# Top-k selection of sparse attention, interleaved by a generator with the stick-breaking stage

**Trace summary.** How to read it: one execution, slowest core, us unless ns; L and a number is a source line. 1 busy time by engine, 2 the same in 40 slices (tenths; PEclk the granted TensorE clock), 3 DMA queues, 4 the chain that set the end, 5 groups by cost and what they waited for, 6 DMA issues and landing times.

```text
span 6935.1 us, 91542 instructions; the slowest of 8 cores (6901.0 to 6935.1 us)
## 1 busy us (share of the span) xinstructions
PE 5321.7 (77%) x26824; PEld 2635.2 (38%) x26824; DVE 2380.5 (34%) x3202; ACT 2683.6 (39%) x5007; POOL 663.8 (10%) x818
## 2 busy tenths in 40 slices
PE   4995999766666669998988895737774468887883
PEld 2764667422222211213222333425442245554331
DVE  3113111122222207888467644021112355554001
ACT  2102001188888856666666664611101022221000
POOL 0010011100000011100000000012210112221110
PEclk7997999899999965556566667868897689999996
DMA  5554555700010020001021102335563267676884
GB/s 125 79 81 122 79 80 71 102 15 15 15 28 15 1 65 10 7 1 38 1 45 31 42 15 63 108 60 54 52 86 60 25 97 67 65 67 61 100 104 126
DMA packets 867585, 394.53 MB, mean 57 GB/s; under 512 B 705182, under 2 KB 849182, under 8 KB 863348
## 3 DMA queue, kind: packets, MB, share of 16 engines
q0 software_dynamic: 611456, 178.03, 26.2%
q1 hardware_dynamic: 255648, 210.64, 10.3%
HBM read 495.23 MB, written 69.24 MB: 81 GB/s over the span
## 4 chain that ended last, share of the span: by engine, by line
PE 57%; DMA 17%; ACT 10%; DVE 8%; issue 7%; POOL 1%; ACTq 0%; DVEq 0%; SPq 0%; POOLq 0%
PE pg L263 47%; ACT arena L266 10%; PE po L263 10%; DMA arena<-w_up 6%; DVE arena L601 3%; DVE arena L293 2%; DMA arena<-w_in 2%; DMA arena<-xw 2%; DMA arena<-w_proj_sb 2%; DMA arena<-w_proj_dsa 1%; DMA arena<-X3S 1%; DMA arena<-w_out 1%; POOL arena L559 1%; DMA arena<-w_co 1%; DMA arena<-w_ckv 1%
## 5 line engine op out<-in xcount | busy, mean ns | idle before, releaser
L263 PE MATMUL pg<-arena 128*128 128x342 bf16 (+4 forms) x24624 | 4669.7, 335 | 1235.4 <-ACT arena L266 656.5
L263 PEld LDWEIGHTS pg<-arena 128*128 128x128 bf16 (+1 forms) x24624 | 2445.8, 101 | 3320.9 <-issue 2133.8
L266 ACT ACTIVATE arena<-pg 128x342 bf16<-128x342 f32 (+4 forms) x2131 | 889.6, 446 | 1887.7 <-PE pg L263 1876.7
L266 ACT ACTIVATE arena<-pg,arena 128x512 bf16<-128x512 f32 (+4 forms) x1852 | 1157.5, 629 | 1116.9 <-PE pg L263 1098.2
L263 PE MATMUL po<-arena 128*128 128x512 bf16 (+2 forms) x1933 | 966.3, 511 | 140.6 <-POOL arena L559 83.3
L266 ACT ACTIVATE arena<-arena 128x342 bf16<-128x342 f32 (+5 forms) x869 | 610.9, 704 | 927.5 <-DVE arena L904 423.0
L601 DVE TENSOR_SCALAR_CACHE_REDUCE arena<-arena 128x4096 bf16<-128x4096 f32 (+3 forms) x216 | 928.8, 4300 | 27.3 <-DVE arena L607 2.0
L263 PEld LDWEIGHTS po<-arena 128*128 128x128 bf16 (+1 forms) x1933 | 206.7, 112 | 723.6 <-issue 655.6
L463 DVE TENSOR_TENSOR arena<-arena 128x342 bf16<-128x342 bf16 x664 | 223.1, 336 | 614.2 <-ACT arena L266 592.3
L277 DVE CAST arena<-pg 128x256 bf16<-128x256 f32 (+1 forms) x199 | 102.7, 517 | 846.5 <-PE pg L263 846.5
L293 DVE SCALAR_TENSOR_TENSOR arena<-arena 128x256 bf16<-128x256 f32 (+1 forms) x416 | 214.4, 515 | 481.5 <-ACT arena L266 431.9
(11 more groups left out here) (47 smaller groups left out, 956.7 us busy)
## 6 DMA issues: line engine op xcount, KB each, us to landing
arena<-w_up POOLq DMA_DIRECT2D x192, 256.0 KB, 5.0
arena<-w_in POOLq DMA_DIRECT2D x180, 256.0 KB, 4.8
arena<-xw SPq DMA_DIRECT2D x16, 2048.0 KB, 10.5
arena<-w_down POOLq DMA_DIRECT2D x64, 384.0 KB, 6.9
KT<-arena SPq DMA_DIRECT2D x128, 128.0 KB, 2.7
arena<-w_in POOLq DMA_DIRECT2D x32, 512.0 KB, 7.6
VS<-arena SPq DMA_DIRECT2D x256, 64.0 KB, 1.5
arena<-KT SPq DMA_DIRECT2D x16, 1024.0 KB, 5.1
```

Of the source, the lines that this page charges most:

```text
L263: return fw.op(pe, lambda e: e.matmul(out, lhsT, rhs, start=start, stop=stop), reads, writes)
L266: return fw.op(act, lambda e: e.activation(out, in_, func, **kw), reads, writes)
```

**Starting point.**

| | us |
|---|---|
| time before, median of 3 (lowest, highest) | 7081.0 (6936.4, 7102.7) |
| time of the profiled execution itself | 6936.4 |
| its span, slowest core (all cores) | 6935.1 (6901.0 to 6935.1) |
| TensorE busy | 5321.7 (77%) |
| ScalarE busy | 2683.6 (39%) |
| VectorE busy | 2380.5 (34%) |
| GpSimd busy | 663.8 (10%) |
| stick-breaking stage, in the trace | about 1,366 to 2,463 |
| sparse stage, in the trace | 2,463 to 4,476 |

**Task.**

```python
def stick_breaking_attention(q, k, v):
...
    def block(args):
        q_blk, bi = args
        qpos = bi * QBLOCK + jnp.arange(QBLOCK)
        z = jnp.einsum('bqhd,bshd->bhqs', q_blk.astype(jnp.float32), kf) * scale
        before = kpos[None, :] < qpos[:, None]
        log_keep = jnp.where(before, jax.nn.log_sigmoid(-z), 0.0)
        log_between = lax.cumsum(log_keep, axis=3, reverse=True) - log_keep
        weights = jnp.where(before, jnp.exp(jax.nn.log_sigmoid(z) + log_between), 0.0)
        return jnp.einsum('bhqs,bshd->bqhd', weights.astype(v.dtype), v)
...
def dsa_sparse_attention(q, k, v, q_idx, k_idx, w_idx, rel_bias):
...
        visible = k_chunk[None, :] <= q_chunk[:, None]
        dots = jnp.einsum('bqhi,bsi->bqhs', qib.astype(jnp.float32), k_idx_f) * IDX_DIM ** -0.5
        score = jnp.einsum('bqh,bqhs->bqs', wb.astype(jnp.float32) * IDX_HEADS ** -0.5,
                           jax.nn.relu(dots))
        score = jnp.where(visible[None], score, -jnp.inf)
        _, sel = lax.top_k(score, top)
...
        logits = jnp.where(sel_ok[:, None], logits, -jnp.inf)
        p = jax.nn.softmax(logits, axis=-1)
        return jnp.einsum('bhqk,bqkhd->bqhd', p.astype(v.dtype), v_sel)
```

**Patch.** All selection work (scores, bisection, transposes) moves out of the sparse stage into a generator, which the stick-breaking loop advances by about 1.7 steps after each block ("pump"), so that it is through at 97% of the blocks. The finished masks of a segment are stored to DRAM (on ScalarE's DMA queue) and loaded again in the sparse stage, which now holds nothing but the 24 heads. In the stick-breaking stage the running sum and the mask products move from VectorE to GpSimd; the sixteen diagonal sign matrices of a tile (dg) move from GpSimd to VectorE. The accumulators in PSUM change places: stick-breaking output goes to pg4/pg5, scores keep po0/po1, and the sparse heads get two accumulators for each of their two sums.

```diff
--- before.py
+++ after.py
-        for q in ("sp", "pool"):
-            self.dsems[q] = [[mk(f"d_{q}{i}"), 0] for i in range(n_dsem)]
-        self.dma_i = {"sp": 0, "pool": 0}
+        for q in ("sp", "pool", "act"):
+            self.dsems[q] = [[mk(f"d_{q}{i}"), 0] for i in range(n_dsem if q != "act" else 4)]
+        self.dma_i = {"sp": 0, "pool": 0, "act": 0}
...
+    SELS = [nc.dram_tensor(f"SELS{i}", [128, 32, 342], BF16, kind=skind).ap() for i in range(3)]
...
+            qixb = [sbt(c2, f"qix{i}", [128, 8, 342], BF16) for i in range(2)]
+            ckt, rckt = sbt(c2, "ckt", [128, NIT], F32)
+            fw.dma(ckt, ckv_d, writes=[rckt])
+            accs2 = [sbt(c2, f"dacc{i}", [128, 4096], F32) for i in range(2)]
...
+            selT, rselT = sbt(c2, "selTs", [128, 32, 342], BF16)
...
+            def sel_gen():
+                tiles = [(s_, m_) for s_ in range(3) for m_ in range(3)]
+
+                def part1(s, m):
+                    i0, n, tau_min, nblk, nks = geom(s)
+                    W = 512 * nks
+                    a, nq = TILE_GEOM[m]
+                    qt = s * 3 + m
+                    iq = i0 + a
+                    qix, rqix = qixb[s % 2]
+                    if m == 0:
+                        for hp in range(8):
+                            fw.dma(qix[:, hp, 0:n], QT[2][hp, :, i0:i0 + n], writes=[rqix])
+                    acc, racc = accs2[qt % 2]
+                    selq, rselq = selqb[qt % 2]
+                    dm, rdm = dm16b[qt % 2]
+                    fw.dma(dm[0:nq, 0:W], dmask[iq:iq + nq, 0:W], writes=[rdm], q="pool")
+                    dg, rdg = dgb[qt % 2]
+                    for hh in range(16):
+                        fw.op(dve, lambda e: e.tensor_scalar(dg[0:nq, hh, 0:nq], ident[0:nq, 0:nq], wsgn[0:nq, qt, hh:hh + 1], None, op0=ALU.mult),
+                              [rcm, rwsgn], [rdg])
+                    seq = [(ks, hh) for ks in range(nks) for hh in range(16)]
+                    rr = {}
+
+                    def iA(i):
+                        ks, hh = seq[i]
+                        hp, half = hh // 2, hh % 2
+                        p, rp = next_ps()
+                        mm(p[0:nq, 0:512], qix[64 * half:64 * half + 64, hp, a:a + nq],
+                           kix[64 * half:64 * half + 64, 512 * ks:512 * ks + 512], True, True, [rqix, rkix], [rp])
+                        r_, rr_ = rb_[i % 4]
+                        actf(r_[0:nq, :], p[0:nq, 0:512], AF.Relu, [rp, rwabs], [rr_], scale=wabs[0:nq, qt, hh:hh + 1])
+                        rr[i] = (r_, rr_)
+
+                    def iB(i):
+                        ks, hh = seq[i]
+                        r_, rr_ = rr.pop(i)
+                        psc, rpsc = pO[ks % 2]
+                        mm(psc[0:nq, 0:512], dg[0:nq, hh, 0:nq], r_[0:nq, :], hh == 0, False, [rdg, rr_], [rpsc])
+                        if hh == 15:
+                            mm(psc[0:nq, 0:512], ident[0:nq, 0:nq], dm[0:nq, 512 * ks:512 * ks + 512], False, True, [rcm, rdm], [rpsc])
+                            actf(acc[0:nq, 512 * ks:512 * ks + 512], psc[0:nq, 0:512], AF.Copy, [rpsc], [racc])
+
+                    ns = len(seq)
+                    iA(0)
+                    iA(1)
+                    for i in range(ns):
+                        if i + 2 < ns:
+                            iA(i + 2)
+                        iB(i)
+                        yield
+                    fw.op(dve, lambda e: e.tensor_reduce(sm[0:nq, 0:1], acc[0:nq, 0:W], axis=AX.X, op=ALU.max), [racc], [rsm])
...
+                    for it in range(NIT):
+                        fw.op(dve, lambda e: e.tensor_scalar(selq[0:nq, 0:W], acc[0:nq, 0:W], sm[0:nq, 4:5], 0.0,
+                                                             op0=ALU.is_gt, op1=ALU.add, accum_out=sm[0:nq, 5:6]),
+                              [racc, rsm], [rselq, rsm])
+                        off = -0.5 if it < NIT - 1 else -1.0
+                        fw.op(dve, lambda e: e.tensor_scalar(sm[0:nq, 6:7], sm[0:nq, 5:6], 256.0, off,
+                                                             op0=ALU.is_ge, op1=ALU.add), [rsm], [rsm])
+                        fw.op(dve, lambda e: e.scalar_tensor_tensor(sm[0:nq, 4:5], sm[0:nq, 6:7], wall[0:nq, it:it + 1], sm[0:nq, 4:5],
+                                                                    op0=ALU.mult, op1=ALU.add), [rsm, rwall], [rsm])
+                    fw.op(dve, lambda e: e.tensor_scalar(selq[0:nq, 0:W], acc[0:nq, 0:W], sm[0:nq, 4:5], None, op0=ALU.is_gt),
+                          [racc, rsm], [rselq])
+
+                def part2(s, m):
+                    i0, n, tau_min, nblk, nks = geom(s)
+                    a, nq = TILE_GEOM[m]
+                    selq, rselq = selqb[(s * 3 + m) % 2]
+                    for b0 in range(0, nblk, 4):
+                        nb_ = min(4, nblk - b0)
+                        for j in range(nb_):
+                            b = b0 + j
+                            fw.op(pe, lambda e: e.transpose(pT[:, 128 * j:128 * j + nq], selq[0:nq, 128 * b:128 * b + 128], ident[0:nq, 0:nq]),
+                                  [rselq, rcm], [rpT])
+                        src = pT[:, 0:128 * nb_].rearrange("p (j q) -> p j q", q=128)[:, :, 0:nq]
+                        actf(selT[:, b0:b0 + nb_, a:a + nq], src, AF.Identity, [rpT, rcst], [rselT], scale=30000.0, bias=cst[:, 2:3])
+                        yield
+                    if m == 2:
+                        fw.dma(SELS[s][:, 0:nblk, 0:n], selT[:, 0:nblk, 0:n], reads=[rselT], writes=[rSEL[s]], q="act")
+
+                yield from part1(*tiles[0])
+                for i, (s_, m_) in enumerate(tiles):
+                    if i + 1 < len(tiles):
+                        yield from part1(*tiles[i + 1])
+                    yield from part2(s_, m_)
+
+            selg = sel_gen()
+            sel_steps = 0
+            for s_ in range(3):
+                _, _, _, nblk_, nks_ = geom(s_)
+                sel_steps += 3 * (nks_ * 16 + (nblk_ + 3) // 4)
+            sb_blocks = 8 * sum((OWN0 + i0 + n - 2) // 128 + 1 for (i0, n) in QS)
+            pump_state = [0, 0]
+
+            def pump():
+                pump_state[1] += 1
+                target = min(sel_steps, (sel_steps * pump_state[1] * 100) // (sb_blocks * 97) + 2)
+                while pump_state[0] < target:
+                    try:
+                        next(selg)
+                    except StopIteration:
+                        pump_state[0] = 1 << 30
+                        return
+                    pump_state[0] += 1
+
...
-                    po, rpo = pO[(h * 3 + s) % 2]
+                    po, rpo = (pgen4, pgen5)[(h * 3 + s) % 2]
...
-                            fw.op(dve, lambda e: e.tensor_tensor(spm[:, 0:n], sp_[:, 0:n], m_, op=ALU.mult), [rsp, rsbm], [rspm])
+                            fw.op(pool, lambda e: e.tensor_tensor(spm[:, 0:n], sp_[:, 0:n], m_, op=ALU.mult), [rsp, rsbm], [rspm])
...
-                            fw.op(dve, lambda e: e.tensor_tensor(an[:, 0:n], ap_[:, 0:n], sprev[:, 0:n], op=ALU.add), [rap, rsprev], [ran])
+                            fw.op(pool, lambda e: e.tensor_tensor(an[:, 0:n], ap_[:, 0:n], sprev[:, 0:n], op=ALU.add), [rap, rsprev], [ran])
...
-                            fw.op(dve, lambda e: e.tensor_tensor(wm[:, 0:n], w_[:, 0:n], m_, op=ALU.mult), [rw_, rsbm], [rwm])
+                            fw.op(pool, lambda e: e.tensor_tensor(wm[:, 0:n], w_[:, 0:n], m_, op=ALU.mult), [rw_, rsbm], [rwm])
...
                         stage2b(blocks[k], k)
+                        pump()
                     evac(o_sb[:, h, i0:i0 + n], po[:, 0:n], [rpo], [ro_sb])
+            for _ in selg:
+                pass
...
-        LS.top = L_kix
+        LS.top = L_consts
...
-                for hh in range(16):
-                    fw.op(pool, lambda e: e.tensor_scalar(dg[0:nq, hh, 0:nq], ident[0:nq, 0:nq], wsgn[0:nq, qt, hh:hh + 1], None, op0=ALU.mult),
-                          [rcm, rwsgn], [rdg])
...
-                po, rpo = pgen4
-                pd, rpd = pgen5
+                po, rpo = pO[hc % 2]
+                pd, rpd = (pgen4, pgen5)[hc % 2]
...
-            tiles = [(s_, m_) for s_ in range(3) for m_ in range(3)]
-            heads_after = [[0, 1, 2], [3, 4, 5], [6, 7]]
-            emit_qix(0)
-            emit_tile(0, 0)
-            for i, (s_, m_) in enumerate(tiles):
-                if i + 1 < len(tiles):
-                    sn, mn_ = tiles[i + 1]
-                    if mn_ == 0:
-                        emit_qix(sn)
-                    emit_tile(sn, mn_)
-                emit_tile2(s_, m_)
-                if s_ >= 1:
-                    for h in heads_after[m_]:
-                        emit_head(s_ - 1, h)
-            for h in range(8):
-                emit_head(2, h)
+            for s in range(3):
+                _, n_, _, nblk_, _ = geom(s)
+                st_, rst_ = selTb[s % 2]
```

(79 more changed lines are left out.)

**After the run.** Slower: a run takes 9.8% more time than it did.

| | before | after |
|---|---|---|
| median of the timed runs, us (lowest to highest) | 7102.7 (6927.6 to 7238.3, 13 runs) | 7669.6 (7580.2 to 7890.8, 12 runs) |
| ratio after / before | | 1.098, 95% interval 1.088 to 1.107 |
| span of the profiled execution, us | 6935.1 | 7579.1 |
| stick-breaking stage (after: with all selection), in that trace | 1,366 to 2,463: 1,097 | 1,366 to 4,607: 3,241 |
| sparse stage | 2,463 to 4,476: 2,013 | 4,607 to 5,132: 525 |

Every ratio in this document is of fast runs alone, since in the other runs some of the cores show a lower clock and the time is some per cent longer; the medians in the table take in both, and their own ratio is 1.080.

What follows compares the result with a forecast made beforehand. The prediction had TensorE, and stick-breaking behind it, waiting on VectorE's searches: 6,935 - 1,480 (sparse stage) + (2,100 - 1,095) (mixed stage) + 1,140 (waits) = 7,600 us. It predicted 7,610 us, range 7,400 to 7,840.

Steps and rivals of the forecast that it cites:

- Its mechanism: Mixed stage: next tile's sign diagonals stand behind VectorE's search; TensorE waits, stick-breaking behind it; nine waits, 1,140 us.
- Waits: Mixed stage: TensorE waits nine times behind VectorE's search, last transposes included, about 127 us each, 1,140 us.
- the 13 us of work between: Mixed stage: TensorE's work before it needs the next diagonals, about 5 blocks or 13 us.
- eight generator steps: Mixed stage: TensorE needs the next tile's diagonals after only eight generator steps, about 5 blocks or 13 us.
- Work of the mixed stage: Stick-breaking with 1,104 score steps moved in: 2,100 us taken, against about 1,095 us before.
- a stage bound by ScalarE: Mixed stage: 1,890 us of ScalarE work at 94% busy, 2,010 us, if TensorE keeps clock 0.91.
- one bound by TensorE at half clock: Mixed stage at clock 0.50: 1,104 score steps of 1.05 us plus 3,560 block matmuls of 0.3 us, about 2,250 us.
- Sparse stage: Only 24 heads left: matmuls 475 us plus some 55 us loading bias and selection, 530 us, a gain of 1,480 us.
- Adds on GpSimd: Adds moved to GpSimd, at most 0.9 us each, fit beside the other work.
- The sum: Whole kernel: 6,935 - 1,480 + (2,100 - 1,095) + 1,140 = 7,600 us.
- The way to the other side: Mixed stage: diagonals do not hold TensorE, searches hide wholly, about 6,430 us; faster by over 2% given 0.06.

**Why the prediction was right.**

The forecast was 7,610 us, slower, within 7,400 to 7,840; the measured median is 7,669.6 us against 7,102.7 before (ratio 1.098, interval 1.088 to 1.107). Its mechanism held, and the main cause is the one it named: the change put the sixteen sign diagonals of the next score tile behind the bisection search in VectorE's order, and TensorE, which runs its own instructions in order too, stood at the first matmul that needs them, with all of stick-breaking behind it. In the trace after, TensorE waits eight times, 1,029.7 us, for the diagonals, and once, 129.9 us, for the last search.

- Waits. Nine of about 127 us, 1,140 us, were forecast from the length of a search (130 to 140 us) less the 13 us of work between; 1,159.6 us were measured. The forecast erred in two small things: the diagonals themselves take 4 to 6 us after the search, which makes each wait longer, and it took eight generator steps for every wait, while the first has none before it (131.4 us, where the next two, behind searches of the same width, are 118.6 and 118.1 us).
- Work of the mixed stage. 2,100 us was taken as a compromise between a stage bound by ScalarE (2,010 us) and one bound by TensorE at half clock (2,250 us). Measured: 3,241 - 1,160 = 2,081 us. That the middle of the two came out so near is in part luck, since nothing in the forecast said how long each would hold. It is in fact a mixture of both: at width 4096 stretches with 128-query tiles have a granted clock near 0.90 and take some 200 us with ScalarE 87% busy, those with 86-query tiles 0.53 to 0.57 and some 250 us with TensorE 95% busy.
- Sparse stage. 530 us was forecast from 2,950 matmuls of 0.16 us and a start of 55 us; measured 525 us.
- Adds on GpSimd. They were put at 0.9 us each at most and at no cost, beside the rest: they took 861 ns on average, and TensorE waited 51.9 us in all for them, and 51.4 us for the first of the two masked products.
- The sum. 6,935 - 1,480 + 1,005 + 1,140 is 7,600 us; the 10 us more in the forecast have no term.
- The way to the other side. If the diagonals did not hold TensorE up, it was to be about 6,430 us (the same sum without the waits gives 6,460): with the diagonals put ahead of the search, and nothing else changed, the kernel took 6,662 us (0.956 of before), with GpSimd building them 6,729 us (0.968), and with the evictions of stick-breaking also taken off VectorE 6,554 us (0.943). The counter-case named the right switch and was too low by what it left out. One part is the last search, behind which no other work is left to hide it (128 to 131 us in these three runs and in the kernel after); the forecast had counted this wait among its nine and then called all searches hidden. The other is VectorE's own evictions of stick-breaking output, which also queue behind a search and were worth 99 us between the profiled executions. ScalarE waited 92.5 us for those, because by the code the evictions of both engines write one tile and wait for each other.

That the search is the length of the wait was shown from another side: with 12 bisection steps instead of 24 the nine waits were 616.7 us in all, and the kernel took 7,173 us in the one run made, against 7,580 with 24. And that it is a matter of queue order, not of the diagonals: with the diagonals on GpSimd but the running sum back on VectorE the kernel took 7,618 us, and TensorE waited 1,246.5 us for the sum.

**What to carry to other kernels.**

When work is interleaved in the order of emission, look at each in-order engine that holds a long serial stretch (here 24 dependent passes, 130 to 140 us) and list everything emitted behind it that a busy engine needs soon; one such operation of 0.25 us is worth the whole stretch. Moving it ahead of the stretch was worth as much as moving it to an idle engine, or more. The last stretch has to end well before the loop that it is woven into, else it is exposed, as the last search was here; a run with an earlier last search was not made.

**What the runs showed of the hardware.**

- TensorE's granted clock went with the width of the score tile worked on beside stick-breaking, with exceptions. In stretches with no wait of TensorE for a search or an eviction it was 0.83 to 0.92 at 128 queries, 0.50 to 0.80 at 86 and 0.66 to 0.85 at 114, with nearly the same number of matmuls and the same 512 columns in the score matmuls. The smaller tile took longer at the low clock (258 us against 196 us in the kernel after). The width does not decide alone: before the change, score tiles without stick-breaking beside them, four of the five with 128 queries, ran at 0.50 from 2,560 to 3,205 us, with TensorE 96% busy. The cause was not found.
- During the waits for a search the granted clock was 0.50, the level of 1.2 GHz. After such a wait, when work on a 128-query tile had begun at 1709.0 us, it was 0.50 from 1,709 to 1,713 us, 0.79 from 1,713 to 1,717 and 1.00, the level of 2.4 GHz, from 1,717 to 1,721 us.
- GpSimd's running sum hardly suffered from a search beside it: 861 ns with the searches almost alone, 863 to 881 ns in the runs where both ran at the same time; the search pass at width 4096 took 4,479 ns in all of them. The Trainium skill, page "SBUF — State Buffer", section "SBUF: two separate sides", has VectorE and GpSimd share a port pair only for VectorE operations with two SBUF inputs or in a two-port mode. Operations that may be of that kind grew in the mean when the two engines ran at once: the diagonals on VectorE from 253 to 351 ns, the small update of the search bound (128x1, three operands) from 219 to 304 ns, and the last pass of a search, which writes the mask and no count, from 2.09 to 2.31 us at width 3584. The counting passes of the search, with one f32 input, did not grow. That fits the page, but no trace shows in which mode an operation ran.
